# A prelude in a new order: c first, x in halves, squares added in pairs, each pair of chunks finished in turn

### What does this kernel compute?

```python
def rmsnorm(x, g):
    xf = x.astype(jnp.float32)
    y = xf * lax.rsqrt(jnp.mean(xf * xf, axis=-1, keepdims=True) + EPS)
    return y.astype(x.dtype) * g

def mixer_inputs(x, c, pos, w_ada, b_ada, g_norm, w_in, g_qnorm, w_uq, g_kvnorm):
    shift, scale, gate = jnp.split(jax.nn.silu(c) @ w_ada + b_ada, 3, axis=-1)
    h = rmsnorm(x, g_norm) * (1 + scale[:, None]) + shift[:, None]
    z = h @ w_in
    ...
```

### What was edited?

The two small c rows and ones are loaded first as before, and x now follows at once, in two halves with a semaphore each, ahead of the bias inputs. ScalarE squares two chunks after each tanh of c; VectorE adds the two squares, and TensorE sums the result, four times instead of eight. The copy and store of the bias rows moves behind the root. The copy of each adaLN product on ScalarE (first_sum) now stands behind the two h chunks of the group before, for all of groups 1 to 3. VectorE finishes h_lo of an even chunk right after scaling the next odd one, and also computes that of the last chunk, which ScalarE now writes straight to h_hi. In the first layer qi 0 runs four chunks behind kx instead of three. Ahead of the adaLN products 1, 2 and 3 stand 8, 4 and 4 matmuls of ones with ones, whose result is overwritten. The loads of the adaLN weights share fewer semaphores. The second layer is as before.

```diff
...
         s_x = sem("x_loaded")
-        s_first = [sem(f"first_ada_loaded{g}") for g in range(8)]
+        s_first = [sem(f"first_ada_loaded{g}") for g in range(5)]
         s_const = sem("const_loaded")
...
         s_wlo = sem("weights_lo_ready")
+        s_xa = [sem(f"x_half_loaded{g}") for g in range(2)]
         s_sq = sem("first_squared")
+        s_sa = sem("first_squares_added")
         s_st = sem("first_summed")
...
             sp.dma_start(ones[:, :], A["ones"]).then_inc(s_c, 16)
+            for g in range(2):
+                sp.dma_start(xT[:, 4 * g:4 * g + 4, :], A["xT"][:, 4 * g:4 * g + 4, :]).then_inc(s_xa[g], 16)
             for dst, src in ((relb[:, :], A["relb"]), (onehot, A["onehot"])):
                 sp.dma_start(dst, src).then_inc(s_bias_in, 16)
-            sp.dma_start(xT, A["xT"]).then_inc(s_x, 16)
             for dst, src in ((fold[:, :], A["fold"]), (b_ada[:, :, :], A["b_ada"]), (g_x[:, :, :], A["g_x"]),
...
             for g in halves:
-                sp.dma_start(ada_half[g], A["ada0"][g]).then_inc(s_first[g], 16)
+                sp.dma_start(ada_half[g], A["ada0"][g]).then_inc(s_first[g // 2 if g < 7 else 4], 16)
 
...
             last.then_inc(s_brow, 1)
-            for k in range(KD):
-                pe.wait_ge(s_sq, k + 1)
+            for n in range(4):
+                pe.wait_ge(s_sa, n + 1)
                 for b in range(2):
-                    last = pe.matmul(ps[:, b, 0:HF], ones[:, :], squares[:, k % 3, half(b)],
-                                     start=(k == 0), stop=(k == KD - 1))
+                    last = pe.matmul(ps[:, b, 0:HF], ones[:, :], squares[:, 2 * n % 3, half(b)],
+                                     start=(n == 0), stop=(n == 3))
                 last.then_inc(s_st, 1)
...
                 pe.wait_ge(s_adc, j - 1)
+            for _ in range((0, 8, 4, 4)[j]):
+                pe.matmul(ada_bank(j)[:, 0:P], ones[:, :], ones[:, :], start=True, stop=True)
             for a in range(2):
-                pe.wait_ge(s_first[2 * j + a], 16)
+                pe.wait_ge(s_first[j if j < 3 else 3 + a], 32 if j < 3 else 16)
                 for k in range(4):
...
                 act.activation(th[:, n % 2, :], c_bank[n][:, :], ACT.Tanh, scale=0.5).then_inc(s_tanh, 1)
+                if n % 2 == 0:
+                    act.wait_ge(s_xa[n // 2], 16)
+                for k in (2 * n, 2 * n + 1):
+                    if k >= 3:
+                        act.wait_ge(s_sa if k % 2 == 0 else s_st, (k - 3) // 2 + 1)
+                    act.activation(squares[:, k % 3, :], xT[:, k, :], ACT.Square).then_inc(s_sq, 1)
+            act.wait_ge(s_st, 4)
+            act.wait_ge(s_pre, 1)
+            act.activation(rstd[0].rearrange("p (b t) -> p b t", b=2), ps[:, :, 0:HF], ACT.Sqrt,
+                           bias=eps[:, :], scale=1.0 / D).then_inc(s_rt, 1)
             act.wait_ge(s_brow, 1)
...
             act.dma_start(scratch, rows_sb).then_inc(s_bout, 16)
-            act.wait_ge(s_x, 96)
-            for k in range(KD):
-                if k >= 3:
-                    act.wait_ge(s_st, k - 2)
-                act.activation(squares[:, k % 3, :], xT[:, k, :], ACT.Square).then_inc(s_sq, 1)
-            act.wait_ge(s_st, KD)
-            act.wait_ge(s_pre, 1)
-            act.activation(rstd[0].rearrange("p (b t) -> p b t", b=2), ps[:, :, 0:HF], ACT.Sqrt,
-                           bias=eps[:, :], scale=1.0 / D).then_inc(s_rt, 1)
 
...
                                          in1=c_bank[n][:, :], op0=ALU.add, op1=ALU.mult).then_inc(s_silu, 1)
+                dve.wait_ge(s_sq, 2 * n + 2)
+                acc = squares[:, 2 * n % 3, :]
+                dve.tensor_tensor(acc, acc, squares[:, (2 * n + 1) % 3, :], ALU.add).then_inc(s_sa, 1)
             dve.wait_ge(s_rt, 1)
             dve.reciprocal(rstd[0], rstd[0]).then_inc(s_pre, 1)
-            dve.wait_ge(s_x, 96)
+            dve.wait_ge(s_x, 80)
             dve.tensor_scalar(g_q[:, :, :], g_q[:, :, :], MLA_SCALE, None, ALU.mult).then_inc(s_pre, 1)
...
 
-        a_layer = {s_gin.num: 32, s_gad.num: 16, s_gat.num: 16, s_iq.num: 8, s_raw.num: 2, s_swp.num: 1, s_wtn.num: 1, s_vbf.num: 2, s_vtn.num: 2, s_lat.num: 10, s_lsq.num: 5, s_lst.num: 5, s_lrt.num: 2, s_kv.num: 8, s_qn.num: 8, s_qrw.num: 4, s_qsw.num: 4, s_qr.num: 4, s_hs.num: 4, s_xsq.num: 16, s_xup.num: 16, s_mth.num: 32}
+        a_layer = {s_gin.num: 32, s_gad.num: 16, s_gat.num: 16, s_iq.num: 8, s_raw.num: 2, s_swp.num: 1, s_wtn.num: 1, s_vbf.num: 2, s_vtn.num: 2, s_lat.num: 10, s_lsq.num: 5, s_lst.num: 5, s_lrt.num: 2, s_kv.num: 8, s_qn.num: 8, s_qrw.num: 4, s_qsw.num: 4, s_qr.num: 4, s_hs.num: 3, s_xsq.num: 16, s_xup.num: 16, s_mth.num: 32}
 
...
 
+                lag = QI_LAG + (layer == 0)
                 if layer == 0:
...
 
-                for step in range(KD + QI_LAG):
+                for step in range(KD + lag):
                     if layer == 0 and step in (2, 4):
...
                         pe.wait_ge(s_wlo, split_no["kx", 0] + 1)
-                    if step == QI_LAG:
+                    if step == lag:
                         pe.wait_ge(s_wlo, split_no["qi", 0] + 1)
                     if step < KD:
-                        pe.wait_ge(s_hp if step % 2 else s_he, step // 2 + 1)
+                        if layer == 0 and step == KD - 1:
+                            pe.wait_ge(s_he, KD // 2 + 1)
+                        else:
+                            pe.wait_ge(s_hp if step % 2 else s_he, step // 2 + 1)
                     for n, (tile, b, out) in enumerate(outs):
-                        k = step - (0 if n < 2 else QI_LAG)
+                        k = step - (0 if n < 2 else lag)
                         if 0 <= k < KD:
...
                     first_sum(act, 0)
-                    first_sum(act, 1)
                 for k in range(KD):
-                    if layer == 0 and k in (2, 4):
+                    if layer == 0 and k % 2 == 0 and k:
+                        first_sum(act, k // 2)
                         if k == 2:
                             prepare()
-                        first_sum(act, k // 2 + 1)
                     act.wait_ge(s_xin, k + 1)
-                    if k % 2:
+                    by_pool = k % 2 and (layer or k < KD - 1)
+                    if by_pool:
                         if k >= 5:
...
                     last = act.activation(dst[:, TP:NT], scaled(k)[:, TP:NT], ACT.Identity, bias=mod[:, k, 1:2])
-                    if k % 2:
+                    if by_pool:
                         last.then_inc(s_hs, 1)
...
                                              in1=rstd[0][:, TP:NT], op0=ALU.mult, op1=ALU.mult).then_inc(s_xin, 1)
-                    if k % 2 == 0 and k > 2:
+                    if layer == 0 and k % 2:
+                        h_rest(k - 1)
+                    elif layer and k % 2 == 0 and k > 2:
                         h_rest(k - 2)
-                    elif k == 1:
+                    elif layer and k == 1:
                         h_rest(0)
-                h_rest(KD - 2)
+                h_rest(KD - 2 if layer else KD - 1)
                 if layer == 0:
...
                     rest()
-                for k in range(1, KD, 2):
+                for k in range(1, KD if layer else KD - 1, 2):
                     if layer == 0 and k == 3:
```

### Where does the old version spend its time?

How to read it: one execution, slowest core, us unless ns; L and a number is a source line. 1 busy time by engine, 2 the same in 40 slices (tenths; PEclk the granted TensorE clock), 3 DMA queues, 4 the chain that set the end, 5 groups by cost and what they waited for, 6 DMA issues and landing times.

```text
span 1158.2 us, 19942 instructions
## 1 busy us (share of the span) xinstructions
PE 1083.6 (94%) x7724; PEld 937.2 (81%) x7724; DVE 721.6 (62%) x1512; ACT 476.9 (41%) x1073; POOL 347.1 (30%) x208
## 2 busy tenths in 40 slices
PE   7699999999979999989999999999999999989995
PEld 4398896878858888879978979678777889879994
DVE  1535999554896556655666399975476324664656
ACT  4335545343434434523244453744244443451321
POOL 0235534031212222243334463503011231333340
PEclk9799999899979999989999999999999999998998
DMA  8344122211134434413533312221112122431332
GB/s 354 147 154 137 56 79 72 74 37 37 56 110 144 151 104 136 128 56 112 175 123 95 86 55 92 64 80 44 36 39 69 56 65 73 128 124 60 120 105 78
DMA packets 33490, 113.23 MB, mean 98 GB/s; under 512 B 4586, under 2 KB 5322, under 8 KB 31732
## 3 DMA queue, kind: packets, MB, share of 16 engines
q1 hardware_dynamic: 32068, 109.43, 29.1%
q10 hardware_dynamic: 1328, 2.53, 0.6%
HBM read 104.82 MB, written 7.12 MB: 97 GB/s over the span
## 4 chain that ended last, share of the span: by engine, by line
PE 84%; DVE 7%; ACT 4%; issue 2%; POOL 1%; POOLq 0%; DMA 0%; ACTq 0%; SPq 0%; DVEq 0%
PE pj L673 19%; PE pj L675 18%; PE pj L674 18%; PE po L959 4%; PE ps L885 3%; PE turned L928 3%; PE ps L898 2%; PE pj L833 2%; PE pj L807 1%; PE ps L902 1%; PE po L945 1%; PE pj L818 1%; PE ps L382 1%; PE ps L748 1%; DVE squares L1524 1%
## 5 line engine op out<-in xcount | busy, mean ns | idle before, releaser
L673 PE MATMUL pj<-h_hi,w_hi 128*128 128x272 f32 x1776 | 531.2, 299 | 27.2 <-DVE h_lo L1532 11.2
L675 PE MATMUL pj<-h_lo,w_hi 128*128 128x272 f32 x1776 | 518.9, 292 | 0.0
L674 PE MATMUL pj<-h_hi,w_lo 128*128 128x272 f32 x1776 | 516.4, 291 | 0.0
L1631 POOL TENSOR_TENSOR w_lo<-ring,w_hi 128x1024 fp32r<-128x1024 f32 x112 | 270.3, 2413 | 601.8 <-ACT w_hi L1046 601.5
L673 PEld LDWEIGHTS pj<-h_hi,w_hi 128*128 128x128 f32 x1776 | 340.6, 192 | 45.4 <-issue 27.2
L674 PEld LDWEIGHTS pj<-h_hi,w_lo 128*128 128x128 f32 x1776 | 341.0, 192 | 0.2
L675 PEld LDWEIGHTS pj<-h_lo,w_hi 128*128 128x128 f32 x1776 | 339.7, 191 | 0.0
L1046 ACT ACTIVATE w_hi<-ring 128x1024 fp32r<-128x1024 f32 x112 | 118.9, 1062 | 150.8 <-PE pj L675 136.5
L1481 DVE TENSOR_SCALAR probs<-probs,inv 128x128 f32<-128x128 f32 (+4 forms) x136 | 79.3, 583 | 4.8
L1468 DVE CUSTOM_DVE_ANT_0 logit<-ps,bias_p 128x128 f32<-128x128 f32 (+3 forms) x64 | 28.9, 488 | 84.2 <-PE ps L902 84.0
L1524 DVE CUSTOM_DVE_ANT_0 squares<-ring,silu_c 128x1024 f32<-128x1024 f32 x64 | 80.4, 1257 | 1.3
(11 more groups left out here) (254 smaller groups left out, 1355.8 us busy)
## 6 DMA issues: line engine op xcount, KB each, us to landing
ring<-in_wts SPq DMA_DIRECT2D x150, 512.0 KB, 3.5
wide<-in_ada SPq DMA_DIRECT2D x3, 1024.0 KB, 21.1
ring<-in_wts SPq DMA_DIRECT2D x6, 384.0 KB, 3.1
wide<-in_xT SPq DMA_DIRECT2D x1, 2176.0 KB, 7.8
wide<-in_xT SPq DMA_DIRECT2D x2, 1088.0 KB, 5.6
x_between<-wide ACTq DMA_DIRECT2D x8, 272.0 KB, 2.1
wide<-x_between SPq DMA_DIRECT2D x2, 1088.0 KB, 5.5
bias_p<-in_ada SPq DMA_DIRECT2D x2, 1024.0 KB, 9.9
```

What stands on the lines that cost most here:

```text
L673: pe.matmul(out, hi, h_hi[:, k, half(b)], start=(k == first), stop=False)
L674: pe.matmul(out, lo, h_hi[:, k, half(b)], start=False, stop=False)
L675: return pe.matmul(out, hi, h_lo[:, k, half(b)], start=False, stop=(k == stop))
L1631: pool.tensor_tensor(w_lo[:, slot, :], ring[:, ring_slot[splits[n]], :], w_hi[:, slot, :].bitcast(F32), ALU.subtract).then_inc(s_wlo, 1)
```

### How long did it take before?

| | us |
|---|---|
| median of 3 runs | 1159.55 |
| lowest and highest | 1158.65 and 1162.95 |
| the profiled execution's own time | 1160.03 |
| span of its trace | 1158.2 |
| TensorE busy in the span | 1083.6 (94%) |
| VectorE, ScalarE, GpSimd busy | 721.6, 476.9, 347.1 |
| mean granted TensorE clock | 0.966 of full speed |

### Did it help?

New time over old: 0.9965, so close to no change.

The forecast was 1149.5 us (1143.5 to 1155.5), faster by over 0.5%. The changed kernel took 1157.62 us (median of 20 runs, 1149.3 to 1164.46), the kernel before in the same comparison 1161.11 us. The ratio is 0.9965, 95% interval [0.9951, 0.9980]: about 4 us faster, within half a per cent, and outside the range. The profiled execution took 1157.85 us, with a span of 1156.1 us.

The account below looks back on a forecast made before the run. The prediction took the first 70 us, where TensorE waits for a serial chain through all engines, as the bound. Savings of 1.5 + 5.5 + 4 - 1 = 10 us gave 1149.5 us, range 1143.5 to 1155.5.

Parts of the forecast that it names:

- The sums of squares: Start of the prelude: four paired sums take 11.3 us against 12.5 for the wait and eight sums, saving about 1.5.
- The middle: Between copies of adaLN products 2 and 3, 11.9 us apart: clearing TensorE's order leaves about 6.4 us, saving 5.5.
- The matmuls of ones: Ahead of adaLN products: 16 at 0.2 to 0.4 us, mostly idle time; with product 1's later copy, 1 us lost.
- The end: Prelude's end: shorter waits at clock 0.50, chunk 7 without GpSimd, fourth qi chunk under third weight tile's split save about 4.
- slower VectorE work: Prelude: VectorE and GpSimd slow each other by the order's saving; with low clock and matmul costs, about 1163; slower 0.05.
- the prelude's gain: After the first 70 us TensorE is busy nearly all the time, so the gain should reach the end almost whole.

### Why the forecast of 10 us missed, and where the gain went

**Main cause.** The forecast was 10 us and the change measured 0.9965 [0.9951, 0.9980] of the kernel before, 4.1 us, because it joins a part that gains with two additions that take much of the gain back: adding the squares two by two, and the 16 matmuls of ones. Reordering how h is finished (each adaLN copy behind the h chunks of the group before, qi 0 four chunks behind kx, the last chunk without GpSimd) took, alone, 0.9940 [0.9918, 0.9963], 7.0 us. The change with both additions taken out again (eight sums, no matmuls of ones) took 0.9923 [0.9894, 0.9953], 9.0 us under before, near the 10 that had been forecast. So the two together cost about 5 us, with intervals that overlap by 0.0002.

How these 5 us divide between the two, the times do not settle. Pairing added 0.0045 to the new order alone (0.9985 [0.9962, 1.0008], 5.2 us back) and 0.0034 to the change without matmuls of ones (0.9923 to 0.9957 [0.9936, 0.9978]), but nothing to the change with them (0.9965 [0.9941, 0.9988] with eight sums, 0.9965 with pairs). The matmuls of ones added 0.0011 to the new order alone, 0.0008 to the change, and 0.0042 to the change with eight sums. The traces show where each of the two stands in the chain.

**The sums of squares: the first step that failed.** The forecast had four sums and three turns end in 11.3 us, in place of 12.5 for a wait and eight sums, and called that a saving of 1.5 (its own numbers give 1.3). Four sums and three waits took 4 x 2.18 + 3 x 1.51 = 13.3 us, and ended 1.1 us later than before (26.83 against 25.74), although x came early enough to start them 1.7 us sooner (13.58 against 15.31). A round costs 3.69 us because three buffers force it into a ring: TensorE reads the sum, only then may ScalarE square into that buffer (0.66), VectorE adds (0.73), and TensorE goes on. The second half of the mistake was to read one price of a sum for all eight. In the kernel before, the squares first came 1.82 us apart and later 0.92: TensorE had doubled its rate while it was summing without pause. Two late rows of the kernel before, ScalarE's squares, with the short wait for TensorE at the end:

```profile
22.12 0.66 ACT L426 ACTIVATE squares<-wide 128x544 f32<-128x544 f32 x1 [0.30 <-PE ps L382]
23.03 0.66 ACT L426 ACTIVATE squares<-wide 128x544 f32<-128x544 f32 x1 [0.26 <-PE ps L382]
```

In all six traces with eight sums they took 9.10 to 10.43 us together; in all five with pairs each sum stayed at 2.18 us. Product 0 behind the pairs was slow too: 2.63 us in the changed kernel instead of 1.92, and 3.56 where pairing was added alone; in the latter its copy waited 1.87 us for it. The granted clock reads 1.00 in all these windows, so this rate is seen in durations only. The Trainium skill, page "TensorE: Matmul & The Clock Gate", section "What's actually happening", says that a gate passes half of the array's clock pulses or all of them by how busy the array has been; the durations agree, the granted clock of this stretch does not show it.

**The middle: right mechanism, but the matmuls of ones stood in its way, the second step that failed.** TensorE projects kx chunk by chunk, and in the kernel before product 3 stood in its order behind the steps of chunks 2 and 3 and a wait of 3.44 us. The forecast took 5.5 us from clearing that way. The wait was for h_lo of chunk 2, which VectorE computed only after scaling chunk 4, and that scaling needs product 2, whose copy began at 41.46 us. In the kernel before, the scaling and then h_lo:

```profile
43.73 0.75 DVE L1350 SCALAR_TENSOR_TENSOR logit<-wide,amp,pT 128x512 f32<-128x512 f32 x1
...
44.57 1.98 DVE L1336 SCALAR_TENSOR_TENSOR h_lo<-squares,mod,h_hi 128x512 fp32r<-128x512 f32 x2
```

With the new order alone the copies of products 2 and 3 came 5.57 us apart instead of 11.9, a gain of 6.3. In the changed kernel they were 9.26 apart (7.67 in a second trace), a gain of 2.6. The forecast had put the matmuls of ones mostly in idle time. Here they are not: the two copies were 5.57 or 5.58 us apart in all four traces of the new order without matmuls of ones, and 6.11 to 9.26 in the five with four of them ahead of product 3. The 9.26 is where the clock was low as well: steps 2 and 3 fell into a window of clock 0.53, the four took 1.91 us and the product 2.45.

**The matmuls of ones, the rest of their cost.** The forecast lost 1 us to them and to the later copy of product 1. In the first trace of the changed kernel the eight ahead of product 1 took 3.46 us, and the copy behind them waited 0.57 us for TensorE, so they stood on the chain; in a second trace they took 2.03 us and the copy did not wait. Without all 16 the split of the third weight tile came at 57.89 us, against 61.26 and 58.74 with them. With the new order of h alone they held the granted clock at 1.00 from 30 to 40 us, where it was 0.80 and 0.51 without them, and that split stayed at 54.66 us against 54.42: what they buy they spend. In time two of the three comparisons put them near 1 us (0.0008 and 0.0011) and one near 5 (0.0042); no one of them is told from zero by its intervals.

**The end: right size, mostly by another cause.** From the copy of product 3 to the split of the third weight tile the forecast saved 4 us, naming the low clock first; it went from 12.25 to 7.72, 4.5 less. Of these, 3.6 lie ahead of kx's step for chunk 4, which began 5.15 us after the copy and now 1.57 after it. It had waited for h_lo of chunk 4, which stood behind the scaling of chunk 6 as that of chunk 2 had stood behind chunk 4. Before and after:

```profile
58.51 0.51 PE L673 MATMUL pj<-h_hi,w_hi 128*128 128x272 f32 x1 [3.44 <-DVE h_lo L1336]
```

```profile
55.11 0.37 PE L682 MATMUL pj<-h_hi,w_hi 128*128 128x272 f32 x1
```

The clock and the rest gave the other 0.95: the next two matmuls of that step started 0.13 us apart where they had been 0.23 apart.

**VectorE behind GpSimd.** The forecast named slower VectorE work only as a danger. In the changed kernel it is on the chain twice. First, the scaling of the small tile g_q took 1.25 us where it took 0.11 before, beside GpSimd's split of the first weight tile; the modulation behind it began at 32.36 us though its own input, the fold, ended at 31.46. With it, amp for the first two chunks came 5.80 us after the end of the sums instead of 4.67.

```profile
29.95 2.35 POOL L1646 TENSOR_TENSOR w_lo<-ring,w_hi 128x1024 fp32r<-128x1024 f32 x1 [29.51 <-ACT w_hi L1059]
...
31.08 1.25 DVE L459 TENSOR_SCALAR g_q<-g_q 128x6 f32<-128x6 f32 x1
```

Here the runs do move the split. In the six traces that have x in halves and the bias copy behind the root, ScalarE starts on the first weight tile later (in the changed kernel 1.96 us after the start of the root instead of 0.62), GpSimd follows it, and g_q took 1.23 to 1.26 us; in the five without these two it took 0.11. That the bias copy does it is read from this order of the rows; no run moved it alone. These 1.1 us are more than half of the 1.7 that the earlier x brought. Second, the two small instructions that write amp for the second pair of chunks took 2.07 us together, where they took 0.23 in the kernel before (at 33.83 us), and they end as GpSimd's split of the second weight tile ends.

```profile
38.48 2.37 POOL L1646 TENSOR_TENSOR w_lo<-ring,w_hi 128x1024 fp32r<-128x1024 f32 x1 [0.78 <-ACT w_hi L1059]
...
38.87 2.07 DVE L474 SCALAR_TENSOR_TENSOR amp<-mod,g_x 128x2 f32<-128x2 f32 x2
```

The Trainium skill, page "SBUF — State Buffer", section "Who interferes with whom", says that a VectorE instruction with two inputs in SBUF contends with a GpSimd instruction that reads SBUF. The trace agrees: the VectorE row ends at 40.94 us, GpSimd's at 40.85. All nine traces with the new order have this second delay (1.24 to 2.09 us for the pair), so no run prices it in time. The kernel before had such a delay too, a scaling that took 2.89 us instead of 0.75 at 36.01, but there ScalarE waited for product 2 until 41.46 anyway.

**Does the prelude's gain reach the end?** The forecast said almost whole. The runs do not bear that out, nor do they refute it. Two traces of the kernel before put the split of the third weight tile at 65.61 and 63.15, two of the changed kernel at 61.26 and 58.74: 4.4 us on average. The time fell by 4.1, but the spans of these four traces by only 2.75, so the agreement of 4.4 and 4.1 is in part luck. Four variants reached that split at nearly the same moment, 54.08 to 54.66 us, some 10 us before the kernel before, and measured 0.9923, 0.9940, 0.9951 and 0.9965, gains of 9.0, 7.0, 5.7 and 4.1 us. Behind the prelude the instructions are the same, yet from one weight split (143.14 us before) to the end of the span took 1015.1 and 1015.7 us in the two traces of before, 1016.4 to 1021.3 in six of the others, and 1025.8 to 1027.3 in three. Two of these three are the slowest executions of their variants. One is that with eight sums and no matmuls of ones (1161.23 us, median 1151.53), and its mean granted clock behind that split is lower than that of before, which comes first:

```profile
143.14:400.00 256.86, 242.12 (x1643) 202.43 (x1642) 188.09 (x418) 109.25 (x267) 60.32 (x39) 0.95 0.25 81
```

```profile
132.07:389.00 256.93, 240.16 (x1593) 200.89 (x1591) 185.27 (x406) 105.87 (x259) 60.10 (x38) 0.93 0.24 78
```

Executions of one kernel differ by more than the effects sought here: the changed kernel alone ran from 1149.3 to 1164.46 us. Whether an earlier prelude also makes the rest slower on average stays open.

### What carries over to other kernels?

Halving an engine's work does not shorten a stage if each piece then waits for a turn through two other engines: price the round (here 2.18 + 1.51 us), not the piece, and count the buffers that close the ring. Here TensorE summed without pause and came to half the price per sum (1.82 to 0.92 us), and with pauses of 1.5 us it never did, so read the price late in a stage as well as at its first piece. Filler work is free only where nothing waits behind it: four matmuls ahead of product 3 put it back on the chain. Test the parts of a bundled change apart, and together: here the order of finishing h gave 7 us, and the two additions cost about 5, which single removals from the change (0.0008 and 0) did not show.

### What did the runs show of the hardware beyond what was expected?

- The same kernel's prelude ended 2.46 us apart in two executions (63.15 and 65.61), the changed kernel's 2.52 us (58.74 and 61.26), while the order of instructions was the same: the moments at which TensorE's rate changes move between executions. A difference of 2.5 us at this mark between two single traces proves nothing here.
- Eight float32 matmuls of 128 columns took 2.03 us in one trace and 3.46 in another of the same kernel.
- In the kernel before the granted clock read 1.00 from 15 to 25 us, while a sum of squares (two matmuls of 272 columns) took 1.82 us before the rate doubled and 0.92 after it; that column alone does not show the rate this early.
- A VectorE instruction on 128x6 numbers took 0.11 us in five traces and 1.23 to 1.26 in six, where GpSimd was computing w_lo at the same time.
